# Adding the squares of the second FFN's norm: five tile additions on GpSimd in place of VectorE

## The diff under test

GpSimd gets five additions, `sq_acc += sq[k % 2]` for k = 1 to 5, each behind the same two waits that VectorE had: the square of tile k is there, and the addition before is done. They stand after the four loads of the last adaLN block and before the last two stores. VectorE's `add_squares` returns at once for n = 3. The semaphore counts stay as they were, so ScalarE and TensorE wait for the same numbers.

```diff
@@ -812,6 +812,10 @@
             pool.wait_ge(qs_lo, AH)
             pool.wait_ge(ks_lo, AH)
             ada_block(ADA_LAST)
+            for k in range(1, KD - 2):
+                pool.wait_ge(sq_ready, 2 * KD + k + 1)
+                pool.wait_ge(sq_added, added_before(3) + k - 1)
+                pool.tensor_tensor(sq_acc[:, :], sq_acc[:, :], sq[k % 2][:, :], ALU.add).then_inc(sq_added, 1)
             for t, ready, n in ((1, y_step, 6), (3, y_act, 3)):
                 pool.wait_ge(ready, n)
                 pool.dma_start(y_sample[0][t * P:(t + 1) * P, :], y_tok[:, t, :]).then_inc(v_out, 16)
@@ -2284,7 +2288,7 @@
             def add_squares(n, k):
-                if k == 0 or (k == KD - 1 and n not in LATE) or (k >= KD - 2 and n in (1, 3)):
+                if n == 3 or k == 0 or (k == KD - 1 and n not in LATE) or (k >= KD - 2 and n in (1, 3)):
                     return
```

## The computation

```python
def rmsnorm(x, g):
    x32 = x.astype(jnp.float32)
    y = x32 * lax.rsqrt(jnp.mean(x32 * x32, axis=-1, keepdims=True) + EPS)
    return (y * g.astype(jnp.float32)).astype(x.dtype)

def swiglu(h, wg, wu, wd):
    return (jax.nn.silu(h @ wg) * (h @ wu)) @ wd

# in the second layer (i = 1), for the context (p) and the latent tokens (s)
        xp = xp + mp[2] * op
        xs = xs + ms[2] * os_
        hp = rmsnorm(xp, g_ffn_norm[i]) * (1 + mp[4]) + mp[3]
        hs = rmsnorm(xs, g_ffn_norm[i]) * (1 + ms[4]) + ms[3]
        xp = xp + mp[5] * swiglu(hp, w_ffn_gate[i], w_ffn_up[i], w_ffn_down[i])
        xs = xs + ms[5] * swiglu(hs, w_ffn_gate[i], w_ffn_up[i], w_ffn_down[i])
```

## Baseline

| | |
|---|---|
| median of three runs | 1680.06 us |
| profiled execution, its own time | 1682.3 us |
| its span | 1680.5 us |
| TensorE busy | 1621.0 us, 96% of the span |
| VectorE busy | 1174.0 us, 70% |
| ScalarE busy | 845.0 us, 50% |
| GpSimd busy | 97.4 us, 6% |
| granted TensorE clock, mean | 0.985 of full speed |

### Its profile

How to read it: one execution, slowest core, us unless ns; L and a number is a source line. 1 busy time by engine, 2 the same in 40 slices (tenths; PEclk the granted TensorE clock), 3 DMA queues, 4 the chain that set the end, 5 groups by cost and what they waited for, 6 DMA issues and landing times.

```text
span 1680.5 us, 28352 instructions
## 1 busy us (share of the span) xinstructions
PE 1621.0 (96%) x10988; PEld 1521.9 (91%) x10988; DVE 1174.0 (70%) x2033; ACT 845.0 (50%) x1460; POOL 97.4 (6%) x147
## 2 busy tenths in 40 slices
PE   6999999998999999999999999999889999999997
PEld 4878788798999999999989999998879999999997
DVE  5536455678857858767767887787878588586775
ACT  4534525356524515334547777786655244253444
POOL 1111110200000000000000000000000000000000
PEclk9999999999999999999999999999989999999998
DMA  9544453632333323432322222213122232232312
GB/s 319 167 154 138 134 186 107 198 85 76 120 107 101 120 70 88 122 92 91 100 72 75 65 74 63 78 45 120 56 76 70 79 88 80 67 97 64 101 40 87
DMA packets 230393, 171.06 MB, mean 102 GB/s; under 512 B 10643, under 2 KB 210998, under 8 KB 230262
## 3 DMA queue, kind: packets, MB, share of 16 engines
q1 hardware_dynamic: 216182, 120.37, 24.8%
q0 software_dynamic: 14080, 48.90, 8.5%
HBM read 160.32 MB, written 4.72 MB: 98 GB/s over the span
## 4 chain that ended last, share of the span: by engine, by line
PE 92%; DVE 3%; ACT 2%; issue 1%; DMA 1%; SPq 0%; POOL 0%; DVEq 0%; ACTq 0%; POOLq 0%
PE acc L832 44%; PE acc L1215 28%; PE side L1215 4%; PE side L1394 2%; PE side L1439 1%; PE acc L1439 1%; PE side L867 1%; PE work L1368 1%; DVE x L2658 1%; PE work L867 1%; PE side L1054 1%; PE acc L1036 0%; PE acc L867 0%; PE work L1394 0%; PE acc L1088 0%
## 5 line engine op out<-in xcount | busy, mean ns | idle before, releaser
L832 PE MATMUL acc<-h_hi,w_hi 128*128 128x320 f32 x1006 | 243.9, 324 | 8.5 <-DVE w_lo L2283 2.5
L832 PE MATMUL acc<-h_lo,w_hi 128*128 128x320 f32 x1006 | 231.8, 312 | 0.0
L832 PE MATMUL acc<-h_hi,w_lo 128*128 128x320 f32 x1006 | 230.8, 311 | 0.0
L832 PEld LDWEIGHTS acc<-h_hi,w_hi 128*128 128x128 f32 x1006 | 166.3, 191 | 35.7 <-issue 21.0
L2658 DVE SCALAR_TENSOR_TENSOR x<-acc,mods,x 128x320 f32<-128x320 f32 (+2 forms) x249 | 94.1, 434 | 135.2 <-PE acc L832 135.1
L1215 PE MATMUL acc<-h_hi,w_hi 128*128 128x322 f32 x616 | 169.9, 317 | 13.6 <-ACT u_t L1924 13.6
L832 PEld LDWEIGHTS acc<-h_lo,w_hi 128*128 128x128 f32 x1006 | 170.9, 191 | 0.0
L832 PEld LDWEIGHTS acc<-h_hi,w_lo 128*128 128x128 f32 x1006 | 170.8, 190 | 0.0
L1215 PE MATMUL acc<-ax_hi,ff_hi 128*128 128x322 f32 x528 | 166.9, 316 | 3.5 <-issue 3.5
L1215 PE MATMUL acc<-ax_lo,ff_hi 128*128 128x322 f32 x528 | 165.5, 313 | 0.0
L1215 PE MATMUL acc<-ax_hi,ff_lo 128*128 128x322 f32 x528 | 165.5, 313 | 0.0
(11 more groups left out here) (461 smaller groups left out, 3569.8 us busy)
## 6 DMA issues: line engine op xcount, KB each, us to landing
a_raw<-in_w_ada_dram POOLq DMA_DIRECT2D x80, 512.0 KB, 6.0
ff_raw<-in_w_ffn_gate_dram SPq DMA_DIRECT2D x88, 256.0 KB, 3.3
ff_raw<-in_w_ffn_up_dram SPq DMA_DIRECT2D x88, 256.0 KB, 4.3
w_raw<-in_w_gla_in_dram SPq DMA_DIRECT2D x24, 512.0 KB, 3.8
ff_raw<-in_w_ffn_down_dram SPq DMA_DIRECT2D x32, 384.0 KB, 3.4
w_raw<-in_w_diff_qkv_dram SPq DMA_DIRECT2D x24, 512.0 KB, 3.9
ff_raw<-in_w_ffn_down_dram SPq DMA_DIRECT2D x32, 320.0 KB, 3.2
a_left<-in_w_ada_dram SPq DMA_DIRECT2D x8, 512.0 KB, 9.7
```

What stands on the lines that cost most here:

```text
L832: mm = pe.matmul(out[:, s, 0:HALF + s * more], w[:, k * P:(k + 1) * P], a(k)[:, s * HALF:(s + 1) * HALF + s * more], start=(k == 0 and n = ...
```

## A guess before measuring

The prediction took the path TensorE, x update, two VectorE sums, 4.4 us of ScalarE, TensorE to bound the hand-over to the second FFN. Removal 0, replay 1.4 and clock 0.5 gave +1.9 us on 1680.06: 1682.0, range 1679.3 to 1686.0.

## On the chip

Change in run time: +0.19%.

The changed kernel takes 1683.72 us (median of 20 runs), the kernel before 1679.48 (20 runs of it, those shown ahead among them). The ratio of the executions is 1.0019, 3.2 us, with a 95% interval of 1.0012 to 1.0026: 2.0 to 4.4 us slower. Forecast was +1.9 us. The profiled execution took 1684.32 us, with a span of 1682.5, 2.0 above the span before; 0.33 of that was there ahead of the edited stage (TensorE's last two projection products, which follow a wait of 2.21 us, start at 1193.44 in place of 1193.11).

What follows compares the result with a forecast made beforehand.

Steps and rivals of the forecast that it cites:

- The removal is worth 0: Hand-over to the second FFN: taking five additions, 3.7 us, off VectorE gains nothing; faster rival 1676.4 us, chance 0.03.
- The 0.48 us of idle time: VectorE's idle time before the x update of tile 7 at 1211.05, read as VectorE already waiting for TensorE.
- An addition takes 1.6 us: Each GpSimd addition of two 128x640 operands takes 1.6 us, the middle of 1.3 and 1.8.
- the estimate of 1.4: GpSimd addition on 640 columns, estimated from the skill's 4497 ns for 2048; the stage would then lose 0.4 us.
- VectorE and GpSimd exclude each other while both read SBUF: In the edited stage, GpSimd additions and VectorE instructions with two SBUF inputs block each other; VectorE waits 1.5 us per addition.
- The weaker reading: Exclusion in the stage only partial, so the loss goes towards 0; part of the no-cost rival, 1680.1 us, chance 0.18.
- The replay: Stage from 1199.8 us with the engines exclusive: 6.69 us of steps plus 7.5 of additions make u_t 1.4 us late.
- The clock: Behind the longer TensorE stall of 4.9 us, matmuls at the 1.2 GHz level cost 0.5 us more, bounds 0 and 1.3.
- The sum: Whole kernel: 1.4 us of replay plus 0.5 of clock, +1.9 us, giving 1682.0 us.

Runs made afterwards that it cites:

- the removal alone: Changed kernel with a one-column GpSimd MEMSET in place of each addition, sums of tiles 1 to 5 left out: 1.0005 of the kernel before.
- half the columns: Changed kernel with GpSimd additions on 320 of the 640 columns, the other columns' additions left out: 1.0001 of the kernel before.
- reads nobody waits for: Kernel before, its additions kept on VectorE, plus five GpSimd additions of x tiles 0 and 1 into a scratch tile: 1.0021 of the kernel before.
- writes of the same length: Changed kernel with three GpSimd MEMSETs on scratch tiles in place of each addition, sums left out: 1.0000 of the kernel before.
- a read beside a PSUM update: Kernel before with only the fifth addition on GpSimd, beside VectorE's x update of tile 7: 0.9998 of the kernel before.

## Afterwards

### Why the prediction was right

- *The removal is worth 0.* Shown by the removal alone, 1.0005. The 0.48 us of idle time from which the prediction argued is there in the trace of before whose clock was low ahead of the stage. In the second, where it was not, VectorE's x update of tile 7 (1208.24) follows without idle time and the stall is 3.99, against the 3.50 of half the columns at the same clock: by these two stalls the removal would win about 0.5 us there, which is too little for the times to show.
- *An addition takes 1.6 us.* 1.58 undisturbed. The Trainium skill (GPSIMD Engine Reference, section 3.1) has 4497 ns for 2048 columns, 2.20 ns per column; the slope of 2.19 between the two widths agrees, and the estimate of 1.4 that the prediction worked out from it lacks only the fixed 0.18.
- *VectorE and GpSimd exclude each other while both read SBUF.* Shown by three runs: reads nobody waits for cost 3.5 us, writes of the same length and a read beside a PSUM update nothing that the times show. The weaker reading that I kept open is out: 0.49 us became 1.85. The Trainium skill (SBUF — State Buffer, section Who interferes with whom) also says that a GpSimd instruction that only writes does not contend with such a VectorE instruction; the MEMSETs agree, at 0.49 us beside them.
- *The replay: 1.4 us.* 1.97 at the clock of the first trace, 3.0 at the higher, a case that the prediction did not have. In the first the step that was mis-sized is that a GpSimd addition starts only where VectorE runs out of such operations. It entered between two that followed one another directly: the sum at 1199.31 stands right behind the split that ended at 1199.40, and took 1.85. So addition 1 came ahead of that sum, square 2 was late, and additions 2 and 3 stood back to back (3.63 us) ahead of the x update of tile 6, which the replay had beside addition 3. One addition, the fifth, ran beside an x update, and only part of it.
- *The clock: 0.5 us.* 0.8 behind this stall; then 1.1 came back behind the next, which no term of mine had. The prediction let the time at the lower clock grow with the stall. The traces do not bear that out: stalls of 3.50, 3.99, 5.47 and 7.00 us were followed by 3.28, 5.42, 4.96 and 5.48 us of it. It also took half of that time as lost, where the starts of the matmuls give 0.44.
- *The sum.* The terms 1.4 + 0.5 = 1.9 measured 2.0 + 0.8 - 1.1 = 1.7 in the stage, and the 0.33 of the span ahead of it makes 2.0. That 1.9 comes so near is in part luck: the replay was 0.6 too low, the clock 0.8 too high, and at the higher clock ahead of the stage the change costs 3.0.
- *The median* moved by 4.24 us and the ratio says 3.2, more than the 1.9. Of the changed kernel's 20 executions 11 took 1683.67 us or more and nine 1682.69 or less; of those of before 5 of 20 took 1681.20 or more and the others less than 1681 (22 of 71 with those that ran beside the experiments). The three traces with a low clock ahead of the stage lie in the upper groups (1682.3 before, 1684.32 and 1684.28 after), the two without in the lower (1679.45 and 1681.35). That this holds for every execution is inferred, not shown. The medians of the upper groups differ by 1.6 us and those of the lower by 3.8, near the 1.7 and the 3.0 of the stage in the traces; and the median of the changed kernel stands in its upper group, that of before in its lower. Why the changed kernel has more executions in the upper group stays open.

### What to carry to other kernels

An engine that looks idle in the busy shares is not free help: here, elementwise work with SBUF inputs that moved from VectorE to GpSimd made each wait for the other, so five moved additions of 0.74 us cost VectorE 5.9 us. Look first whether VectorE waits at the next hand-over; if it does, taking work off it wins nothing, and the order of the engine that it waits for, or that waits for it, is where the time is (4.7 us here by moving one copy and one split). Read that wait from more than one execution: the 0.48 us seen in one was absent in another, and the cost to P6 was 1.96 us in one pair and 3.00 in the other. If GpSimd is to help, put its reads beside VectorE work that reads PSUM, or let it only write.

### What the runs showed of the hardware that was not expected

GpSimd can take its turn between two VectorE instructions that follow one another directly (1199.31 us, 1.85 us), although near the start of the kernel it had waited through two of them; what decides which of the two goes first was not found. VectorE's lengthened instructions end shortly after GpSimd's own (the sum at 1199.31 ends at 1201.16, the addition at 1200.81, 0.35 us earlier); since such a sum takes 0.49 us by itself, the wait is over some 0.1 us before GpSimd's instruction is. The same matmuls, behind the same wait of 2.2 us, ran at the lower of the two clock levels in some executions of one kernel and at the higher in others; that alone moves TensorE's arrival at the stall by 1.5 us (21.5 us in place of 19.95).
